# Modulation weights by input channel in eight pieces, and the first key job by channel halves

### What is the reference?

```python
silu_c = jax.nn.silu(c)
silu_cc = jax.nn.silu(c_ctx)
mod_x = (silu_c @ w_mod[layer] + b_mod[layer])[:, None, :]      # w_mod: 1024 x 6144
mod_c = silu_cc @ w_mod[layer] + b_mod[layer]
sh1, sc1, g1, sh2, sc2, g2 = jnp.split(mod_x, 6, axis=-1)
csh1, csc1, cg1, csh2, csc2, cg2 = jnp.split(mod_c, 6, axis=-1)
h_x = modulate(rmsnorm(x, attn_norm[layer]), sh1, sc1)          # h * (1 + scale) + shift
h_c = modulate(rmsnorm(ctx, attn_norm[layer]), csh1, csc1)
...
p = (h @ w_in).astype(jnp.float32)                              # then conv, gates, scans, SwiGLU
```

### What does the change do?

The host lays `w_mod` out by input channel: eight pieces of 128 channels x 2,048 columns (1 MB each) in place of four of 1,024 channels x 512 columns. TensorE takes each piece as it lands and adds to all four banks, so all four rows are complete after the last piece. VectorE evicts rows 0 and 2, ScalarE rows 1 and 3. The context's tokens are loaded after four pieces (4 MB) in place of three groups (6 MB). VectorE's two halves of the low weights move behind the forming of h: the first before, the second after the low part of h. ScalarE's first half of the high weights comes after the rows, its second after h. The first half-column of `K0` waits for channels 0 to 3 and for 4 to 7 apart.

```diff
-        mod_rows = ytmp[0:2, :, :].rearrange("p a n -> p (a n)")
+        wst_at = lambda k: flat_kn(wst[k // 2])[:, 2048 * (k % 2):2048 * (k % 2) + 2048]
+        ROW0 = [0, 0, 0, 0]
+        mod_rows = lambda g: ytmp[0:2, 2 * g:2 * g + 2, :].rearrange("p a n -> p (a n)")
...
-            for g in range(4):
-                sp.dma_start(wst[g][:, :, :], t["w_mod"][g]).then_inc(wmod_in[g], 16)
-                if g == 2:
+            for k in range(KD):
+                sp.dma_start(wst_at(k), t["w_mod"][k]).then_inc(wmod_in[k], 16)
+                if k == 3:
                     sp.dma_start(xt[:, :, :], x_at[0]).then_inc(x_in, 16)
...
-                pe.wait_ge(w_done, JOB_PIECE[kind(j)] + 1)
+                if (b, j) != (0, "K0"):
+                    pe.wait_ge(w_done, JOB_PIECE[kind(j)] + 1)
...
                         for k in range(KD):
+                            if (b, j, c) == (0, "K0", 0) and k % (KD // 2) == 0:
+                                half = k // (KD // 2)
+                                pe.wait_ge(h_done, half + 1)
+                                pe.wait_ge(w_first_done if half == 0 else w_done, 1)
...
-            def mod_rows_of(g):
-                pe.wait_ge(wmod_in[g], 16)
-                for k in range(KD):
-                    mm = pe.matmul(PA[g][0:2, :], silu_c[:, :, k], wst[g][:, k, :], start=k == 0, stop=k == KD - 1)
-                mm.then_inc(row_full, 1)
+            def mod_rows_of(k):
+                pe.wait_ge(wmod_in[k], 16)
+                for g in range(4):
+                    mm = pe.matmul(PA[g][ROW0[g]:ROW0[g] + 2, :], silu_c[:, :, k], wst_at(k)[:, 512 * g:512 * g + 512], start=k == 0, stop=k == KD - 1)
+                    if k == KD - 1:
+                        mm.then_inc(row_full, 1)
 
             pe.wait_ge(silu_v, 3)
-            for g in range(3):
-                mod_rows_of(g)
+            for k in range(KD - 1):
+                mod_rows_of(k)
             sum_squares(0)
-            mod_rows_of(3)
+            mod_rows_of(KD - 1)
             pe.wait_ge(tab_in, 16)
-            pe.wait_ge(row_out, 4)
-            for c in range(2 * KD):
-                mm = pe.transpose(PL[0][:, 2 * c:2 * c + 2], mod_rows[:, c * P:(c + 1) * P], ident[0:2, 0:2])
+            for g in range(4):
+                pe.wait_ge(row_act if g % 2 else row_dve, g // 2 + 1)
+                for c in range(4 * g, 4 * g + 4):
+                    mm = pe.transpose(PL[0][:, 2 * c:2 * c + 2], mod_rows(g)[:, (c % 4) * P:(c % 4 + 1) * P], ident[0:2, 0:2])
             mm.then_inc(mod_full, 1)
             for b in range(NBLK):
-                pe.wait_ge(h_done, 2 * (b + 1))
+                if b:
+                    pe.wait_ge(h_done, 2 * (b + 1))
...
             act.wait_ge(zeroed, 1)
-            for g in range(4):
-                if g == 2:
-                    square(0)
-                if g == 3:
-                    root(0)
-                    split_first(0)
-                    split_first(1)
-                act.wait_ge(row_full, g + 1)
-                act.activation(mod_rows[:, 512 * g:512 * g + 512], PA[g][0:2, :], ACT.Copy).then_inc(row_out, 1)
+            square(0)
+            root(0)
+            for g in (1, 3):
+                act.wait_ge(row_full, 4)
+                act.activation(mod_rows(g), PA[g][ROW0[g]:ROW0[g] + 2, :], ACT.Copy).then_inc(row_act, 1)
+            split_first(0)
             act.wait_ge(mod_done, 3)
             form_h(0, 2)
             form_h(0, 3)
             split_h(0)
+            split_first(1)
...
             scale_x(0)
-            rest_first(0)
-            rest_first(1).then_inc(w_done, 1)
+            for g in (0, 2):
+                dve.wait_ge(row_full, 4)
+                dve.tensor_copy(mod_rows(g), PA[g][ROW0[g]:ROW0[g] + 2, :]).then_inc(row_dve, 1)
...
             dve.tensor_copy(h_hi[:, 0, 0:4, :], h_raw[:, 0, 0:4, :]).then_inc(h_first, 1)
+            rest_first(0).then_inc(w_first_done, 1)
             rest_h(0)
+            rest_first(1).then_inc(w_done, 1)
```

More of the change, by code:

```diff
@@ L286, in stage_project @@
         recb = sb("recb", [P, TB, REC])
+        flat_kn = lambda x: x[:, :, :].rearrange("p k n -> p (k n)")
         wst = [hi_space[1], hi_space[3], recb[:, :, :].rearrange("p t n -> p (t n)")[:, 0:KD * 512].rearrange("p (k n) -> p k n", k=KD), w_raw[3]]
         ytmp = sb("ytmp", [P, 8, BT])
-        mod_rows = ytmp[0:2, :, :].rearrange("p a n -> p (a n)")
+        wst_at = lambda k: flat_kn(wst[k // 2])[:, 2048 * (k % 2):2048 * (k % 2) + 2048]
+        ROW0 = [0, 0, 0, 0]
+        mod_rows = lambda g: ytmp[0:2, 2 * g:2 * g + 2, :].rearrange("p a n -> p (a n)")
         sq, sq_lo = pair("sq", [P, 2, 512])
@@ L316, in stage_project @@
             sem("tab_in"), sem("col_in"), sem("conv_in"), sem("heads_in"), sem("small_in"), sem("sel_in"))
-        wmod_in = [sem(f"wmod_in{g}") for g in range(4)]
+        wmod_in = [sem(f"wmod_in{k}") for k in range(KD)]
         w_in = [sem(f"w_in{p}") for p in range(len(W_PIECES))]
@@ L320, in stage_project @@
         w_first, w_first_split = [sem(f"w_first{i}") for i in range(2)], sem("w_first_split")
+        w_first_done = sem("w_first_done")
         h_first = sem("h_first")
@@ L325, in stage_project @@
             sem("silu_a"), sem("silu_v"), sem("mod_full"), sem("mod_done"), sem("nega_a"), sem("nega_done"))
-        row_full, row_out = sem("row_full"), sem("row_out")
+        row_full, row_act, row_dve = sem("row_full"), sem("row_by_act"), sem("row_by_dve")
         job_full, conv_step, conv_done, silu_done = sem("job_full"), sem("conv_step"), sem("conv_done"), sem("silu_done")
@@ L3067, in shared_inputs @@
         **{f"w_piece{p}": by_partition(np.concatenate(w_state if p < STATE_PIECES else w_own, 1)[:, c0:c1]) for p, (c0, c1) in enumerate(W_PIECES)},
-        "w_mod": np.stack([by_partition(i["w_mod"][0][:, 512 * g:512 * g + 512]) for g in range(4)]), "w_gate_up": gate_up, "cols": np.concatenate([column(a) for a in cols], 1),
+        "w_mod": np.ascontiguousarray(i["w_mod"][0][:, :2 * D].reshape(KD, P, 2 * D)), "w_gate_up": gate_up, "cols": np.concatenate([column(a) for a in cols], 1),
         "w_mod_rest": i["w_mod"][0][:, 2 * D:].reshape(KD, P, MOD_PIECES, MODC).transpose(2, 0, 1, 3).reshape(MOD_PARTS, P, MODC),
```

### What did one profiled run look like?

How to read it: one execution, slowest core, us unless ns; L and a number is a source line. 1 busy time by engine, 2 the same in 40 slices (tenths; PEclk the granted TensorE clock), 3 DMA queues, 4 the chain that set the end, 5 groups by cost and what they waited for, 6 DMA issues and landing times. The chain is left out here.

```text
span 1083.2 us, 18796 instructions; the slowest of 8 cores (1070.3 to 1083.2 us)
## 1 busy us (share of the span) xinstructions
PE 984.8 (91%) x7140; PEld 859.6 (79%) x7140; DVE 656.1 (61%) x1354; ACT 505.8 (47%) x1096; POOL 297.5 (27%) x385
## 2 busy tenths in 40 slices
PE   5797999999999999988888989887898979999996
PEld 0295989889898998978777988766777459999995
DVE  0586566675757757436489677766476445554554
ACT  0535253442524525155535888675722344444442
POOL 0161415043140522203114844876520000000000
PEclk9898999999999999998999999989898989999998
DMA  8932525435254362647645444212162804544531
GB/s 272 313 115 64 171 59 186 150 110 191 65 190 116 129 205 62 202 137 249 169 129 167 147 130 119 60 40 59 40 214 65 285 15 182 193 175 175 179 133 40
DMA packets 55531, 154.38 MB, mean 143 GB/s; under 512 B 6641, under 2 KB 34065, under 8 KB 47634
## 3 DMA queue, kind: packets, MB, share of 16 engines
q1 hardware_dynamic: 55442, 153.18, 44.8%
HBM read 123.92 MB, written 29.25 MB: 141 GB/s over the span
## 5 line engine op out<-in xcount | busy, mean ns | idle before, releaser
L511 PE MATMUL acc<-h_hi_r,first_r 128*128 128x256 f32 x640 | 121.0, 289 | 5.6 <-DVE h_lo_r L798 5.6
L673 ACT ACTIVATE ytmp<-ytmp 128x512 f32<-128x512 f32 x38 | 24.0, 632 | 188.5 <-DVE ytmp L876 188.5
L511 PEld LDWEIGHTS acc<-h_hi_r,first_r 128*128 128x128 f32 x640 | 103.3, 197 | 5.6 <-DVE h_lo_r L798 5.6
L520 PE MATMUL acc<-w_hi_r,h_hi_r 128*128 128x512 f32 (+1 forms) x296 | 105.6, 357 | 0.0
L2750 PE MATMUL ga<-h_hi,gu_hi 128*128 128x256 f32 x352 | 100.9, 287 | 4.0 <-DVE h_lo_r L2908 4.0
L520 PE MATMUL acc<-w_hi_r,h_lo_r 128*128 128x512 f32 (+1 forms) x296 | 103.5, 350 | 0.0
L520 PE MATMUL acc<-w_lo_r,h_hi_r 128*128 128x512 f32 (+1 forms) x296 | 103.2, 349 | 0.0
L1025 POOL TENSOR_TENSOR sq<-ytmp 128x512 f32<-128x512 f32 x20 | 24.4, 1218 | 283.4 <-ACT ytmp L673 283.4
L2750 PE MATMUL ga<-h_lo_r,gu_hi 128*128 128x256 f32 x352 | 100.8, 286 | 0.0
L2750 PE MATMUL ga<-h_hi,first_r 128*128 128x256 f32 x352 | 100.7, 286 | 0.0
L511 PE MATMUL acc<-h_lo_r,first_r 128*128 128x256 f32 x320 | 92.1, 288 | 0.0
(11 more groups left out here) (378 smaller groups left out, 2543.9 us busy)
## 6 DMA issues: line engine op xcount, KB each, us to landing
records<-recb SPq DMA_DIRECT2D x9, 2832.0 KB, 15.9
first<-w_gate_up SPq DMA_DIRECT2D x22, 1024.0 KB, 5.7
mod_w<-w_mod_rest SPq DMA_DIRECT2D x128, 128.0 KB, 2.3
wd<-w_down SPq DMA_DIRECT2D x22, 512.0 KB, 3.5
w_lo<-w_piece SPq DMA_DIRECT2D x4, 2048.0 KB, 14.5
xt<-x_chain_t SPq DMA_DIRECT2D x7, 1024.0 KB, 8.1
rin_even<-records SPq DMA_DIRECT2D x12, 512.0 KB, 3.6
first<-records SPq DMA_DIRECT2D x22, 256.0 KB, 4.7
```

Of the source, the lines that this page charges most:

```text
L511: mm = pe.matmul(a[:, c * BT:(c + 1) * BT], w[:, k, at], h[:, k, :], start=k == 0 and n == 0, stop=k == KD - 1 and n == 2)
L520: mm = pe.matmul(a[:, 0:GROUP_COLS[g]], h[:, k, tok], w[:, k, :], start=k == 0 and n == 0, stop=k == KD - 1 and n == 2)
L673: act.activation(y, y, ACT.Silu).then_inc(silu_done, 1)
```

### How long did it take before?

| what | value |
|---|---|
| time, median of 3 runs (range) | 1082.13 us (1081.71 to 1083.15) |
| profiled execution: span of its slowest core, 4 | 1083.2 us |
| spans of the 8 cores in it | 1070.3 to 1083.2 us |
| TensorE matmul busy, share of the span | 984.8 us, 91% |
| VectorE busy | 656.1 us, 61% |
| ScalarE busy | 505.8 us, 47% |
| GpSimd busy | 297.5 us, 27% |
| fourth modulation group: issued, and from issue to landing | 4.96 us, 30.6 us |
| TensorE busy from 60 to 80 us, from 80 to 110 us | 20.0 us, 23.34 us |
| VectorE busy from 60 to 80 us, from 80 to 110 us | 16.58 us, 20.34 us |

### What was predicted before the run?

TensorE bounds the opening only in part, most later work fully. Rows end 4.0 us earlier; first key matmul, counted at 48.4 us, gains 2.7, less half a microsecond for clock: 2.2 us, so 1080.0 us (1078.2 to 1082.0).

### Faster or slower?

About level: a run takes 0.25% less time than it did.

The changed kernel takes 1079.55 us (median of 22 runs, 1074.49 to 1148.8) against 1082.31 us for the kernel before, timed beside it (22 runs, 1077.54 to 1179.01). The ratio is 0.9975 with a 95% interval of 0.9965 to 0.9986, so the kernel is faster by 0.25%, about 2.8 us. The predicted 1080.0 us lies 0.45 us above it. Some executions of both kernels fell into a slower state, up to the highest times given here; the ratio is taken from the others.

A forecast was written before the change was run, and what follows sets the result against it.

The forecast's parts named there:

- TensorE keeps up with the pieces, and 3.5 us of matmuls behind the last landing, near 35.6 us, end the rows near 39.2 us: Modulation rows: each 1 MB piece needs 3.5 us, only one remains after the last landing, so rows end 4.0 us earlier.
- 8.4 us from the rows to the first key matmul, half a microsecond more than before: Between rows' end and first key matmul: 8.4 us against 7.9, VectorE's low-weight work outweighing faster eviction; start near 47.6 us.
- the 0.6 us assumed: Row eviction: two engines evicting were to shorten the way to the first h by perhaps 0.6 us.
- The first key job, started on half of its low weights, stops for the second half: First key job: after 12 matmuls (2.6 us) it stops until 51.0 us, equal to an uninterrupted start at 48.4 us.
- 0.8 us of stop and 0.5 us of clock: First key job: allowances for the stop (start 47.6 us counted as 48.4) and for the low granted clock (half a microsecond).
- VectorE gives part of it back: Opening, VectorE: low-weight halves of 2.29 us each now stand between h_hi and low h, and after low h.
- the broken start: First key job's interrupted start, at low granted clock: counted as 48.4 us, perhaps costing half a microsecond more.

### Why was the prediction right, and where a step was off?

**The outcome and its cause.** The forecast was a gain of about 2.2 us, carried to the end, for 1080.0 us; measured were 1079.55 us against 1082.31 us, a ratio of 0.9975 (0.9965 to 0.9986). The main cause is the earlier end of the modulation rows, 40.12 us instead of 42.95 us (means of the cores), and it comes from the layout: a load of 1 MB by input channel can be multiplied when it lands, while a group of 512 columns has to be there with all its 2 MB. With the column groups put back and all else of the change kept, the rows ended at 43.06 us, the first key matmul started at 51.13 us (before 51.12, with the change 48.18), and the cores' spans, adjusted by a fit for their granted clock, were 3.6 us (2.9 to 4.3) longer than with the change. The time itself is near the forecast partly by luck: the rows ended later than forecast, and the way from there to the first key output lost less than was allowed.

**The new order is needed too, for another reason than its own speed.** With the new layout alone, the rows ended at 40.24 us but the first key matmul started at 52.02 us, 0.90 us later than before: ScalarE sat waiting for the second half of the key weights, which it had to split before it could evict the rows, and the distance from the rows to the first key matmul grew to 11.78 us. In the kernel before the same order made that distance 7.46 to 9.03 us over the cores, mean 8.17; with the change it is 8.06 us on every one.

**Step: TensorE keeps up with the pieces, and 3.5 us of matmuls behind the last landing, near 35.6 us, end the rows near 39.2 us.** This step had the wrong landing. The end came at 40.12 us (39.72 us on core 4), half a microsecond to one later. The last piece landed at 34.69 us and TensorE began on it only at 36.51 us (means), because earlier pieces were still to be multiplied. What held these up is the fifth piece, which is queued behind the context's tokens: it landed at 25.65 us, 7.4 us after the fourth (18.23 us), where the other pieces came 2.9 to 3.5 us apart. TensorE stood still for it for 0.51 to 1.90 us over the cores, and from its landing the four pieces left and the sum of squares took 14.46 to 14.49 us on every core: 25.65 + 14.47 = 40.12 us. With the column groups put back the first load behind the context's tokens landed at 28.59 us, and 28.59 + 14.47 = 43.06 us; the 2.94 us between the two are the gain of the layout at this place. In the kernel before, with the context's tokens a group later, it was indeed near the last landing: 35.59 us, TensorE on it 0.04 to 1.02 us later, and 7.03 us of matmuls. As an estimate from these landings, with the last piece's landing as the limit the rows would end near 34.69 + 3.60 = 38.3 us, 1.8 us sooner than they do; the context's tokens behind a later piece were not run, so this stays open. The Trainium skill, page "DMA: Bandwidth & Descriptors", section "Queues, rings and completion order", says that descriptors are consumed in ring order on each DMA engine; the trace agrees, fourth piece, context's tokens and fifth piece landed in the order of their issue (17.98, 20.93 and 25.25 us on core 4).

**Step: 8.4 us from the rows to the first key matmul, half a microsecond more than before.** It was 8.06 us. The 7.9 us before were those of core 4; over the cores the mean was 8.17 us, so nothing was lost here. Two engines for the rows give 0.5 to 0.7 us of it (with ScalarE alone 8.55 to 8.74 us), near the 0.6 us assumed.

**Step: the first key job, started on half of its low weights, stops for the second half.** That half was forecast for 51.0 us and came at 48.78 + 2.28 = 51.06 us on core 4, with a stop of 0.50 us. Counted from the first key matmul to its output on VectorE, the stop and the slower start cost 0.45 us (8.41 against 7.96 us, means), less than the 0.8 us of stop and 0.5 us of clock that were allowed. The granted clock was 0.50, the lower of the two levels, from 44 to 51 us, after TensorE had been idle, but the kernel before had it too (its key matmuls went at 0.21 us until about 55.2 us). The Trainium skill, page "TensorE: Matmul & The Clock Gate", section "What's actually happening", gives the idle state as the lower of the two levels; the 0.50 after the idle stretch agrees.

**Step: VectorE gives part of it back.** Right about the start, wrong about what comes through. With the low part of the first key weights left out (two operations of 2.28 us on VectorE) the first key matmul started 2.08 us sooner after the rows, but at the first key output 0.53 us was left, and at 84 us 0.54 us. VectorE's next large operation, 4.43 us for the low part of the second weights, stands ahead of that output and starts in every one of these kernels 0.1 us after ScalarE has finished the high part (VectorE at 51.63 us with the change, 51.72 us with the two operations left out). So ScalarE's order is the next limit, which the forecast did not price. ScalarE now splits the second half of the first weights (1.89 us) behind h, and the low part of the second weights moved forward by only 1.88 us (53.51 to 51.63 us), where the rows moved by 2.83 us. It did not harm the time yet, because VectorE had waited 1.15 us for the first key output before and still waits 0.53 us.

**How the errors add up.** The rows ended 0.9 us later than forecast, the distance to the first key matmul was 0.3 us shorter, and the broken start cost about 0.9 us less than allowed; together this gives 2.5 us of gain at the first key output against 2.2 us forecast.

**What stays open.** The direct timings of the variants could not tell a quarter of a per cent with the clocks that they had. That the kernel with the groups is 1.5 us slower than the kernel before, by the adjusted spans, is explained only for 0.45 us.

### What carries over to other kernels?

When a sum waits for a long load, cut the load along the dimension that is summed over: then the work on each piece can begin when that piece is there, 2.94 us sooner here with pieces of 1 MB than with groups of 2 MB. Then look for the landing from which the consumer never stops again. It need not be the last one: here it was the first piece behind another load that was put into the stream, with 14.47 us of work left. Look also at what stands in program order between the early result and its reader: an engine that first waits for a later load (here the split of weights that landed near 41 us) takes the whole gain away. Before pricing work that delays one engine's start, find what the next reader of the result waits for besides; 2.08 us at the start was worth 0.53 us ten microseconds on, because ScalarE held VectorE there.

### What was unexpected?

- A row of 2 x 512 in PSUM costs VectorE 0.64 us (1.28 for two) and ScalarE 0.5 us (2.02 for four). Few partitions do not make it cheap: one such ACTIVATE of ScalarE takes 579 ns, and one of 128 x 512 out of PSUM 588 ns, so the number of such copies counts.
- In the stretch from 8 to 13 us the granted clock is shown as 1.00, yet the f32 modulation entries started 0.85 us apart until about 12 us and 0.43 us apart from then on, as those of the kernel before did from 12.4 to about 17.9 us. With the change this slow stretch lies ahead of TensorE's stop at the fifth piece, which takes it up.
- The same kernel took 1082.31 us in the first comparison and 1111.37 us beside the experiments, the latter with core clocks of 0.93 in the middle.
